# Selected values in two column halves of the array, four products in a row, with the probabilities added up on GpSimd

## The chip, the cores and the metric

The kernel runs on all 8 cores of one Trainium2 chip. Each core computes 256 of the 2048 rows of the output and exchanges nothing with the others. The metric is the device time of the slowest core, in microseconds.

## The reference, cut to what matters

One layer of a decoder: an RMS norm, one combined projection, three groups of heads (retention, a short convolution, and sparse attention), an output projection and a squared-ReLU feed-forward network. The change is in the sparse attention, and there in one of its three branches, the *selected* one. Each query picks 8 blocks of 64 keys (a top-k over block scores), and attends to them causally:

```python
def masked_softmax(scores, mask):
    s = jnp.where(mask, scores.astype(jnp.float32), NEG_INF)
    p = jnp.exp(s - jnp.max(s, axis=-1, keepdims=True)) * mask
    return p / jnp.maximum(jnp.sum(p, axis=-1, keepdims=True), 1e-30)

def sel_block(args):
    ...
    p = masked_softmax(jnp.einsum('bghqd,bgqkd->bghqk', q_b, k_g), mask)
    return jnp.einsum('bghqk,bgqkd->bghqd', p.astype(v_g.dtype), v_g)
```

There are 8 query heads in 2 groups of 4; a group shares its keys and values, which are 64 wide. All numbers are 32-bit floats.

## The kernel before, in words

A core's program has three phases: the projection (to about 270 us of the profiled execution), the mixers (to about 487 us) and the output phase (w_out and the feed-forward network). The change is in the mixers alone.

A core has two tiles of 128 queries, and with 2 key groups that makes four *units*, `u` = 0 to 3. In a unit the 4 heads times 128 queries stand side by side as 512 columns. The selected branch does not gather keys. It goes over all 15 key tiles of 128 keys (units 0 and 1) or all 16 (units 2 and 3), 62 in all, and blocks that were not chosen get a score so low that the exponential is 0. For each key tile `j` there is

- `scores`: two or three TensorE products into one of two score banks (`score_ps`, lines 1793, 1795 and, on the diagonal, 1798), 128 keys x 512 columns, in the fast 32-bit form (`F32R`);
- the exponential by ScalarE (line 1419) from that bank into one of `PR` = 5 buffers `probs`;
- `values`: one product (line 1828) in full 32-bit precision that adds values x probabilities of this tile into a bank of PSUM, 66 rows x 512 columns. Rows 0 to 63 are the values; `v_s` has two more columns, of ones, so row 64 is the sum of the probabilities, the denominator of the softmax.

When a unit's tiles are through, `lift` (ScalarE, line 1402) copies the 66 rows to SBUF, `turn` (TensorE, line 1836) transposes them head by head, and `post` (VectorE, lines 1627 to 1638) divides by the denominator, gates and adds.

The order of all this is one list of steps (`Plan.steps`) that every engine walks through, each doing its own part of a step. Within it `own` holds the unit's selected steps, `ahead` what is done for later units (the window branch, the compressed branch, the top-k, and the *maxima*: products with the same keys, line 1751, that VectorE reduces to a maximum per query, line 1567). `merge` spreads one list over the other. Before the change `own` alternates: scores of tile j+1, then values of tile j. The last unit has nothing left to do ahead but a convolution on VectorE.

Semaphores: TensorE's product into a score bank waits until ScalarE has read the one before the last (`score_read`); ScalarE's exponential waits until the buffer's former contents were used by a values product (`probs_used`). GpSimd has no work in the mixers after the retention heads are done, well before unit 0 begins; in the output phase it works again.

## Time and profile before

| | us |
|---|---|
| Median of 2 runs | 701.97 (701.3 to 702.64) |
| Profiled execution, its own time | 707.03 |
| Its span, slowest core (core 4) | 705.2 |
| Spans of all cores | 693.7 to 705.2 |
| TensorE busy on core 4 | 654.5 (93%) |
| VectorE, ScalarE, GpSimd busy | 322.8, 257.7, 210.0 |
| Selected part of the mixers, from unit 0's first scores to unit 3's turn | about 357 to 485 |

The profile has one line for each group of instructions: line, engine, operation, what is written and read, count, busy time and mean duration. A product in full 32-bit precision stands in it as two records (and two weight loads, PEld), each of which streams its columns for half of the product's time. A record's duration also holds the way through the array, so two neighbouring records overlap in the listing; how long TensorE is really taken is the distance from one start to the next. PEclk is the granted TensorE clock as a share of its full speed, 1.0 for 2.4 GHz and 0.5 for 1.2 GHz.

### The profile page before, as it was taken

The page shows a single profiled execution, that of the slowest core. Times are in us where ns is not written, and L with a number is a line of the kernel's source. Part 1 is how long each engine was busy: PE and PEld are TensorE (multiplying, and loading weights), DVE is VectorE, ACT ScalarE, POOL GpSimd, SP SyncE. Part 2 cuts the span into 40 slices and gives each one's busy share as a digit, 9 for nine tenths or more (in the row PEclk, how much of TensorE's full clock was granted, in tenths as well). Part 3 has the DMA queues.
Part 4 walks back from the last instruction along what each step waited for, and adds up shares of the span by engine and source line. Part 5 has one row for each costly group of instructions (what it writes and reads, how often), then busy time and mean ns, then how long its engine had stood idle before and what let it go on. Part 6 is the DMA issues. An engine that isn't in the chain of part 4 may idle for free. (4 is left out here: it accounts for less than half of the span.)

```text
span 705.2 us, 9331 instructions; the slowest of 8 cores (693.7 to 705.2 us)
## 1 busy us (share of the span) xinstructions
PE 654.5 (93%) x3752; PEld 537.2 (76%) x3752; DVE 322.8 (46%) x546; ACT 257.7 (37%) x400; POOL 210.0 (30%) x184
## 2 busy tenths in 40 slices
PE   1899999999999998798889999997989999999997
PEld 1788998899889997565545455444889999898996
DVE  3373544353326453533664736633647433424323
ACT  4552344133223632522123434345345433334330
POOL 1662255135422525521000000000225343342522
PEclk9899999999999998667579999997999999999999
DMA  7843342433126692700000000002636556555311
GB/s 199 260 142 128 113 98 76 142 113 104 54 51 193 161 226 65 239 0 0 1 0 1 0 1 0 1 0 67 232 120 239 206 173 218 178 181 183 115 61 60
DMA packets 27019, 77.59 MB, mean 110 GB/s; under 512 B 3520, under 2 KB 10560, under 8 KB 24896
## 3 DMA queue, kind: packets, MB, share of 16 engines
q1 hardware_dynamic: 26976, 77.00, 35.5%
q8 instruction: 30, 0.49, 0.3%
q14 instruction: 13, 0.11, 0.0%
HBM read 73.84 MB, written 3.15 MB: 109 GB/s over the span
## 5 line engine op out<-in xcount | busy, mean ns | idle before, releaser
L1945 POOL TENSOR_TENSOR out_down_lo<-lasting_down_raw,out_down_hi 128x2048 fp32r<-128x2048 f32 x17 | 79.0, 4649 | 286.4 <-ACT out_down_hi L1995 286.4
L2121 PE MATMUL out_up<-out_x2T_hi,out_up_hi 128*128 128x256 f32 x256 | 73.2, 286 | 1.9 <-DVE out_x2T_lo L2064 1.9
L2121 PE MATMUL out_up<-out_x2T_lo,out_up_hi 128*128 128x256 f32 x256 | 73.2, 286 | 0.0
L2121 PE MATMUL out_up<-out_x2T_hi,out_up_lo 128*128 128x256 f32 x256 | 73.1, 286 | 0.0
L1419 ACT ACTIVATE mix_probs<-mix_score 128x512 f32<-128x512 f32 x74 | 43.9, 598 | 73.7 <-PE mix_score L1795 54.8
L1828 PE MATMUL mix_selected<-mix_probs,kept_v_s 128*66 128x512 f32 x124 | 64.2, 601 | 0.0
L1567 DVE TENSOR_REDUCE mix_part_max<-mix_maxima 128x1 f32<-128x512 f32 (+1 forms) x64 | 42.7, 674 | 38.2 <-PE mix_maxima L1751 27.3
L1995 ACT CAST out_down_hi<-lasting_down_raw 128x2048 fp32r<-128x2048 f32 x20 | 38.1, 1906 | 46.7 <-PE out_acc L2103 44.1
L730 PE MATMUL proj_ret<-kept_w_tail_hi,proj_xT_hi 128*128 128x512 f32 x128 | 52.1, 407 | 2.0 <-POOL kept_w_tail_lo L372 2.0
L730 PE MATMUL proj_ks<-proj_w_head_hi,proj_xT_hi 128*128 128x256 f32 x192 | 53.6, 279 | 0.0
L730 PE MATMUL proj_ks<-proj_w_head_lo,proj_xT_hi 128*128 128x256 f32 x192 | 53.5, 279 | 0.0
L730 PE MATMUL proj_ks<-proj_w_head_hi,proj_xT_lo 128*128 128x256 f32 x192 | 53.5, 279 | 0.0
L2121 PEld LDWEIGHTS out_up<-out_x2T_hi,out_up_hi 128*128 128x128 f32 x256 | 49.8, 194 | 2.6 <-issue 2.1
L579 DVE SCALAR_TENSOR_TENSOR proj_xT_lo<-proj_x_raw,proj_gain,proj_xT_hi 128x256 fp32r<-128x256 f32 x64 | 39.7, 688 | 25.4 <-ACT proj_xT_hi L458 25.4
L730 PE MATMUL proj_ret<-kept_w_tail_lo,proj_xT_hi 128*128 128x512 f32 x128 | 51.3, 401 | 0.0
L730 PE MATMUL proj_ret<-kept_w_tail_hi,proj_xT_lo 128*128 128x512 f32 x128 | 51.2, 400 | 0.0
L730 PE MATMUL proj_kv<-proj_xT_hi,proj_w_head_hi 128*128 128x256 f32 x128 | 37.0, 289 | 15.0 <-DVE proj_w_head_lo L571 12.4
L2075 DVE TENSOR_SCALAR out_relu<-out_up 128x512 f32<-128x512 f32 x16 | 11.1, 692 | 86.7 <-PE out_up L2121 86.7
L2121 PEld LDWEIGHTS out_up<-out_x2T_lo,out_up_hi 128*128 128x128 f32 x256 | 49.9, 195 | 0.5
L2103 PE MATMUL out_acc<-out_down_hi,out_f_hi 128*128 128x512 f32 x128 | 50.0, 391 | 0.0
L2103 PE MATMUL out_acc<-out_down_lo,out_f_hi 128*128 128x512 f32 x128 | 50.0, 390 | 0.0
L2121 PEld LDWEIGHTS out_up<-out_x2T_hi,out_up_lo 128*128 128x128 f32 x256 | 49.8, 195 | 0.0
(348 smaller groups left out, 1601.6 us busy)
## 6 DMA issues: line engine op xcount, KB each, us to landing
lasting_up_raw<-in_w_up_blocks SPq DMA_DIRECT2D x16, 1024.0 KB, 4.9
lasting_down_raw<-in_w_down SPq DMA_DIRECT2D x16, 1024.0 KB, 4.9
proj_x_raw<-in_x_chunks SPq DMA_DIRECT2D x16, 512.0 KB, 6.2
proj_x_nat<-in_x_rows SPq DMA_DIRECT2D x16, 512.0 KB, 3.7
proj_w_raw<-in_w_blocks SPq DMA_DIRECT2D x14, 512.0 KB, 6.3
lasting_down_raw<-in_w_out SPq DMA_DIRECT2D x4, 1024.0 KB, 6.3
proj_w_late<-in_w_blocks SPq DMA_DIRECT2D x6, 512.0 KB, 4.9
kept_w_early<-in_w_blocks SPq DMA_DIRECT2D x4, 512.0 KB, 15.2
```

Source lines behind the costliest of these rows:

```text
L579: sub = nc.vector.scalar_tensor_tensor(out=x_lo[:, at, c:c + CHUNK], in0=x_raw[:, half, k, :], scalar=gain[:, at:at + 1], in1=x_hi[:, at, ...
L730: mm = nc.tensor.matmul(out, left(k), right(k), start=k == 0 and n == 0, stop=k == KT - 1 and n == len(pairs) - 1)
L1419: ins = nc.scalar.activation(probs[:, p % PR, :], score_ps[n % 2][:, :], ACT.Exp)
L1567: nc.vector.tensor_reduce(dst, bank[:, 0:keys], AX_X, ALU.max).then_inc(maxima_read, 1)
L1828: mm = nc.tensor.matmul(bank[0:VROWS, :], v, probs[:, p % PR, :], start=j == tiles[0], stop=j == tiles[-1])
L1945: return sub(dn_lo[:, d % 2, :, :], dn_raw[:, d % 2, :, :], dn_hi[:, d % 2, :, :].bitcast(F32), ALU.subtract)
L1995: nc.scalar.copy(dn_hi[:, d % 2, :, :], dn_raw[:, d % 2, :, :]).then_inc(dn_hi_done, 1)
L2075: nc.vector.tensor_scalar(relu[:, :, :], ps, 0.0, None, ALU.max).then_inc(relu_done, 1)
L2103: mm = nc.tensor.matmul(acc[t * CB + c][:, :], left[:, k, rows], w[:, d % 2, k, cols], start=first and k == 0 and n == 0, stop=last and k ...
L2121: mm = nc.tensor.matmul(up_ps[n % 2][:, j * T:(j + 1) * T], w[:, n % 2, k, cols], h[:, k, :], start=k == 0 and i == 0, stop=k == KT - 1 an ...
```

## The change

1. The values product takes only the 64 columns of values (`v[:, 0:HEAD]`) and writes rows 0 to 63 of the bank for even key tiles and rows 64 to 127 for odd ones (by position in the unit's list), that is, with the left or the right 64 columns of the 128 x 128 array. Each half accumulates on its own.
2. The sums of the probabilities are no longer a row of that product: GpSimd adds the `probs` buffers of a unit up, one 128 x 512 addition a key tile after the first (58 in all), in one of two buffers `prob_sums`.
3. `lift` copies 128 rows instead of 66. `turn` is no longer 4 transposes: for each head one product of the lifted rows with two identities one above the other (`ident_twice`), which transposes and adds the two halves, and one product of `prob_sums` with two columns of ones, which adds up over the keys. It waits for GpSimd's last addition of the unit.
4. The order: `Plan.selected` puts up to six scores first and then four values in a row (`TOGETHER` = 4), again and again; the last group has three in units 0 and 1. `merge` keeps a group of four whole.
5. `PR` goes from 5 to 8, and an exponential into a buffer of the selected branch also waits until GpSimd has added its former contents.

```diff
+TOGETHER = 4
@@ class Plan
-            own = [("scores", u, SLC, keys[0])]
-            for before, j in zip(keys, keys[1:]):
-                own += [("scores", u, SLC, j), ("values", u, SLC, before)]
+            own = self.selected(u, keys)
...
-            self.steps += own[:1]
+            self.steps += own[:2]
             if u >= 1:
                 self.steps += [("turn", u - 1, SLC), ("post", u - 1, SLC)]
-            self.steps += own[1:5]
+            self.steps += own[2:5]
             if u + 1 < units:
                 self.steps += self.select(u + 1)
                 ahead = merge(self.selected_maxima(u + 1), ahead)
-            self.steps += merge(own[5:] + [("values", u, SLC, keys[-1]), ("lift", u, SLC)], ahead)
+            for step in merge(own[5:] + [("lift", u, SLC)], ahead):
+                self.steps += step if isinstance(step, list) else [step]
@@
+    def selected(u, keys):
+        steps = [("scores", u, SLC, j) for j in keys]
+        for n in range(0, len(keys), TOGETHER):
+            batch = [("values", u, SLC, j) for j in keys[n:n + TOGETHER]]
+            scores_ahead = n + TOGETHER + 2
+            steps.insert(min(scores_ahead + n // TOGETHER, len(steps)), batch)
+        return steps
@@
-    PR = 5
+    PR = 8
@@ GpSimd
+            for u in plan.units:
+                keys = plan.key_tiles(u, SLC)
+                if u >= 2:
+                    pool.wait_ge(turn_sum[SLC], u - 1)
+                for k, j in enumerate(keys):
+                    if k == 0:
+                        continue
+                    slot = plan.probs_n[u, SLC, j] % PR
+                    other = probs[:, plan.probs_n[u, SLC, keys[0]] % PR, :] if k == 1 else prob_sums[:, u % 2, :]
+                    pool.wait_ge(score_read, plan.scores_n[u, SLC, j] + 1)
+                    if plan.added_n[u, SLC, j] > 1:
+                        pool.wait_ge(probs_added, plan.added_n[u, SLC, j] - 1)
+                    nc.gpsimd.tensor_tensor(prob_sums[:, u % 2, :], other, probs[:, slot, :], ALU.add)\
+                        .then_inc(probs_added, 1)
@@ ScalarE, exponential
-                        act.wait_ge(probs_used, plan.values_n[plan.probs_by[p - PR]] + 1)
+                        last = plan.probs_by[p - PR]
+                        act.wait_ge(probs_used, plan.values_n[last] + 1)
+                        if last[1] == SLC:
+                            act.wait_ge(probs_added, plan.added_n[last])
@@ TensorE, values
+                    elif branch == SLC:
+
+                        half = tiles.index(j) % 2
+                        mm = nc.tensor.matmul(selected_ps[u % 2][half * HEAD:(half + 1) * HEAD, :], v[:, 0:HEAD],
+                                              probs[:, p % PR, :], start=j in tiles[:2], stop=j in tiles[-2:])
@@ TensorE, turn
+                    if branch == SLC:
+                        pe.wait_ge(probs_added, plan.added_n[u, SLC, plan.key_tiles(u, SLC)[-1]])
+                        for h in range(HPG):
+                            queries = slice(h * P, (h + 1) * P)
+                            nc.tensor.matmul(bank[:, h * VROWS:h * VROWS + HEAD], lifted[SLC][:, queries],
+                                             ident_twice[:, :], start=True, stop=True)
+                            mm = nc.tensor.matmul(bank[:, h * VROWS + HEAD:(h + 1) * VROWS],
+                                                  prob_sums[:, u % 2, queries], v_s[:, 0, 0, HEAD:],
+                                                  start=True, stop=True)
```

The beginning of unit 3 on TensorE (L1793 and L1795 are scores, L1798 the mask of the diagonal tile, L1836 the turn of unit 2, L1828 the values), before:

```order
L1770 MATMUL mix_score<-consts_ident_r,mix_neg_max_selected 128x128 x4
L1793 MATMUL mix_score<-consts_qa,kept_ka_s 128x512
L1795 MATMUL mix_score<-mix_qb,kept_kb_s 128x512
L1836 MATMUL mix_selected<-lasting_ident,mix_lifted_selected 128x66 x4
L1793 MATMUL mix_score<-consts_qa,kept_ka_s 128x512
L1795 MATMUL mix_score<-mix_qb,kept_kb_s 128x512
L1828 MATMUL mix_selected<-mix_probs,kept_v_s 66x512
L1793 MATMUL mix_score<-consts_qa,kept_ka_s 128x512
L1795 MATMUL mix_score<-mix_qb,kept_kb_s 128x512
L1828 MATMUL mix_selected<-mix_probs,kept_v_s 66x512
```

and the same place of the changed kernel, where these lines are 1836, 1838 and 1841 (scores), 1886 and 1888 (turn) and 1872 (values). The fence begins with the last head of unit 2's turn:

```order
L1886 MATMUL mix_selected<-mix_ident_twice,mix_lifted_selected 128x64
L1888 MATMUL mix_selected<-kept_v_s,mix_prob_sums 128x2
L1836 MATMUL mix_score<-consts_qa,kept_ka_s 128x512
L1838 MATMUL mix_score<-mix_qb,kept_kb_s 128x512
L1836 MATMUL mix_score<-consts_qa,kept_ka_s 128x512
L1838 MATMUL mix_score<-mix_qb,kept_kb_s 128x512
L1841 MATMUL mix_score<-consts_causal,consts_ident_bf 128x512
L1836 MATMUL mix_score<-consts_qa,kept_ka_s 128x512
L1838 MATMUL mix_score<-mix_qb,kept_kb_s 128x512
L1836 MATMUL mix_score<-consts_qa,kept_ka_s 128x512
L1838 MATMUL mix_score<-mix_qb,kept_kb_s 128x512
L1872 MATMUL mix_selected<-mix_probs,kept_v_s 64x512 x4
```

The values have moved from between the scores to behind them: two scores stand ahead of the turn and four behind it with no values between, then four values follow each other.

The end of unit 3 on TensorE in the changed kernel, up to the turn of unit 3 (two of its four heads) behind which the output phase begins. Before, scores and values alternate to the end and the turn is one row of 4 transposes:

```order
L1872 MATMUL mix_selected<-mix_probs,kept_v_s 64x512 x4
L1836 MATMUL mix_score<-consts_qa,kept_ka_s 128x512
L1838 MATMUL mix_score<-mix_qb,kept_kb_s 128x512
L1836 MATMUL mix_score<-consts_qa,kept_ka_s 128x512
L1838 MATMUL mix_score<-mix_qb,kept_kb_s 128x512
L1872 MATMUL mix_selected<-mix_probs,kept_v_s 64x512 x4
L1886 MATMUL mix_selected<-mix_ident_twice,mix_lifted_selected 128x64
L1888 MATMUL mix_selected<-kept_v_s,mix_prob_sums 128x2
L1886 MATMUL mix_selected<-mix_ident_twice,mix_lifted_selected 128x64
L1888 MATMUL mix_selected<-kept_v_s,mix_prob_sums 128x2
```

What moved: the last two scores stand ahead of the last four values, and eight products take the place of four transposes.

## Rows read from the trace of the kernel before

**Rows 1.** Spans and mean granted clock of the cores.
```profile
core 4: 705.2 us, clock 0.939
die 0 (median of its cores): 697.5 us, clock 0.953
```
**Rows 2.** Busy time of each engine on core 4, by unit (stretch, length, engines, PEclk).
```profile
357.00:393.00 36.00, 34.36 (x130) 18.41 (x130) 16.75 (x40) 13.46 (x29) 0.00 (x0) 0.96 0.00 1
393.00:430.00 37.00, 35.74 (x148) 19.19 (x146) 21.20 (x53) 14.73 (x31) 0.00 (x0) 1.00 0.00 1
430.00:460.00 30.00, 27.47 (x95) 13.83 (x94) 20.42 (x45) 10.72 (x18) 0.00 (x0) 1.00 0.00 1
461.00:485.00 24.00, 22.57 (x74) 10.71 (x74) 5.62 (x14) 11.30 (x19) 0.00 (x0) 1.00 0.00 0
```
**Rows 3.** TensorE's waits on core 4 between 356 and 487 us.
```profile
PE mix_score L1793 <- ACT consts_qa L1408: 3.0, 4, 0.8
PE mix_maxima L1751 <- DVE mix_part_max L1567: 1.5, 1, 1.5
```
**Rows 4.** Timeline of TensorE, a tile of unit 3 (start, duration, what).
```profile
474.72 0.80 PE L1793 MATMUL mix_score<-consts_qa,kept_ka_s 97*128 97x512 f32 x1
475.59 1.02 PE L1828 MATMUL mix_selected<-mix_probs,kept_v_s 128*66 128x512 f32 x2
...
476.69 0.39 PE L1795 MATMUL mix_score<-mix_qb,kept_kb_s 128*128 128x512 f32 x1
476.92 1.02 PE L1828 MATMUL mix_selected<-mix_probs,kept_v_s 128*66 128x512 f32 x2
```
**Rows 5.** Timeline of TensorE, the two records of a values product apart.
```profile
459.14 1.02 PE L1828 MATMUL mix_selected<-mix_probs,kept_v_s 128*66 128x512 f32 x2
459.57 0.59 PE L1828 MATMUL mix_selected<-mix_probs,kept_v_s 128*66 128x512 f32 x1
```
**Rows 6.** Timeline of TensorE at the end of unit 0 and in the turn behind it.
```profile
391.92 1.03 PE L1824 MATMUL mix_front<-consts_cmp_v,mix_probs 128*128 128x96 f32 x8
392.78 1.02 PE L1828 MATMUL mix_selected<-mix_probs,kept_v_s 128*66 128x512 f32 x2
...
395.50 0.43 PE L1836 MATMUL mix_selected<-lasting_ident,mix_lifted_selected 66*128 66x66 f32 x4
395.74 0.47 PE L1793 MATMUL mix_score<-consts_qa,kept_ka_s 97*128 97x512 f32 x1
```
**Rows 7.** Groups of ScalarE and VectorE, 356 to 487 us (busy, mean ns, idle before).
```profile
L1419 ACT ACTIVATE mix_probs<-mix_score 128x512 f32<-128x512 f32 x68 | 40.3, 598 | 65.5 <-PE mix_score L1795 54.8 <-PE mix_score L1798 10.4
L1567 DVE TENSOR_REDUCE mix_part_max<-mix_maxima 128x1 f32<-128x512 f32 x44 | 30.3, 691 | 30.9 <-PE mix_maxima L1751 25.1 <-PE mix_maxima L1756 5.5
```
**Rows 8.** Groups of GpSimd with two inputs, whole span.
```profile
L1945 POOL TENSOR_TENSOR out_down_lo<-lasting_down_raw,out_down_hi 128x2048 fp32r<-128x2048 f32 x17 | 79.0, 4649 | 286.4 <-ACT out_down_hi L1995 286.4
L372 POOL TENSOR_TENSOR proj_w_head_lo<-proj_w_raw,proj_w_head_hi 128x1024 fp32r<-128x1024 f32 x6 | 15.0, 2493 | 32.4 <-ACT proj_w_head_hi L446 32.3
L406 POOL TENSOR_TENSOR proj_r<-proj_r 128x256 f32<-128x256 f32 x14 | 10.7, 768 | 1.1
L1323 POOL TENSOR_TENSOR mix_o_sq<-mix_o_ret,mix_o_rstd 128x256 f32<-128x256 f32 x2 | 1.2, 614 | 0.2
```
**Rows 9.** Timeline of all engines, first score and turn of unit 3.
```profile
461.98 0.48 PE L1793 MATMUL mix_score<-consts_qa,kept_ka_s 97*128 97x512 f32 x1 [0.76 <-ACT consts_qa L1408]
...
462.72 0.60 ACT L1419 ACTIVATE mix_probs<-mix_score 128x512 f32<-128x512 f32 x1 [0.28 <-PE mix_score L1795]
...
463.37 1.07 PE L1828 MATMUL mix_selected<-mix_probs,kept_v_s 128*66 128x512 f32 x2
...
484.18 0.58 ACT L1402 COPY mix_lifted_selected<-mix_selected 66x512 f32<-66x512 f32 x1 [1.16 <-PE mix_selected L1828]
484.82 0.46 PE L1836 MATMUL mix_selected<-lasting_ident,mix_lifted_selected 66*128 66x66 f32 x4 [0.67 <-ACT mix_lifted_selected L1402]
```
**Rows 10.** Windows of 5 us, core 1, around the change from unit 2 to unit 3.
```profile
460.00:465.00 5.00, 3.87 (x15) 2.15 (x15) 2.24 (x8) 2.36 (x4) 0.00 (x0) 0.77 0.00 0
465.00:470.00 5.00, 5.00 (x15) 2.50 (x14) 3.57 (x9) 1.79 (x3) 0.00 (x0) 0.88 0.00 0
```

More of the change, by code:

```diff
@@ L1015, in __init__ @@
         self.probs_by = list(self.probs_n)
+        self.added_n = {}
+        adds = 0
+        for u in self.units:
+            for k, j in enumerate(self.key_tiles(u, SLC)):
+                adds += k > 0
+                self.added_n[u, SLC, j] = max(adds, adds + (k == 0))
+    @staticmethod
+    def selected(u, keys):
[5 more added lines that the diff above has]
+        return steps
     @staticmethod
@@ L1110, in mixers_phase @@
         probs = m.sb("probs", [P, PR, HPG * P])
+        prob_sums = m.sb("prob_sums", [P, 2, HPG * P])
+        ident_twice = m.sb("ident_twice", [P, HEAD])
         masks = m.sb("masks", [P, CHUNK + 3 * P])
@@ L1210, in mixers_phase @@
         probs_used = m.sem("probs_used")
+        probs_added = m.sem("probs_added")
         window_read = m.sem("window_read")
@@ L1357, in _ @@
                         nc.scalar.copy(ident_bf[:, :], ident[:, :])
+                        for rows in (slice(0, HEAD), slice(HEAD, P)):
+                            nc.scalar.copy(ident_twice[rows, :], ident[rows, rows])
                     elif piece == "high":
@@ L1401, in _ @@
                     bank = selected_ps[u % 2] if branch == SLC else window_bank(u)
-                    nc.scalar.copy(lifted[branch][0:VROWS, :], bank[0:VROWS, :]).then_inc(lift_done[branch], 1)
+                    rows = P if branch == SLC else VROWS
+                    nc.scalar.copy(lifted[branch][0:rows, :], bank[0:rows, :]).then_inc(lift_done[branch], 1)
                 elif kind == "row":
@@ L1825, in _ @@
                                                   start=h == 0, stop=True, skip_group_check=True)
-                    else:
-                        bank = selected_ps[u % 2] if branch == SLC else window_bank(u)
-                        mm = nc.tensor.matmul(bank[0:VROWS, :], v, probs[:, p % PR, :],
+                    elif branch == SLC:
+                        half = tiles.index(j) % 2
+                        mm = nc.tensor.matmul(selected_ps[u % 2][half * HEAD:(half + 1) * HEAD, :], v[:, 0:HEAD],
+                                              probs[:, p % PR, :], start=j in tiles[:2], stop=j in tiles[-2:])
+                    else:
+                        mm = nc.tensor.matmul(window_bank(u)[0:VROWS, :], v, probs[:, p % PR, :],
                                               start=j == tiles[0], stop=j == tiles[-1])
@@ L1834, in _ @@
                     bank = selected_ps[u % 2] if branch == SLC else window_bank(u)
-                    for h in range(HPG):
-                        mm = nc.tensor.transpose(bank[:, h * VROWS:(h + 1) * VROWS],
-                                                 lifted[branch][0:VROWS, h * P:(h + 1) * P],
-                                                 ident[0:VROWS, 0:VROWS])
+                    if branch == SLC:
[7 more added lines that the diff above has]
+                                                  start=True, stop=True)
+                    else:
+                        for h in range(HPG):
+                            mm = nc.tensor.transpose(bank[:, h * VROWS:(h + 1) * VROWS],
+                                                     lifted[WIN][0:VROWS, h * P:(h + 1) * P],
+                                                     ident[0:VROWS, 0:VROWS])
                     mm.then_inc(turn_sum[branch], 1)
```

## The prediction

> **What bounds the kernel now.** First the spans: core 4 ends last, 705.2 us, over 7 us behind the median of die 0 [rows 1]; the profiled execution took 707.0 us, 5.0 more than the median of the runs, 702.0. All cores run the same program, so I work out a difference and subtract it from 702.0. Then the busy time by unit: in the four stretches in which the selected branch runs TensorE is busy 34.4 of 36, 35.7 of 37, 27.5 of 30 and 22.6 of 24 us, with the clock granted at 1.0 almost throughout; VectorE is busy half of it, ScalarE 37 to 47%, GpSimd not at all [rows 2]. What TensorE waits for is short: 3.0 us for the row of maxima at the four beginnings of units, 1.5 us once for VectorE [rows 3]. So this stretch is bound by TensorE, and work taken off it is worth its time until another engine is late.
>
> What a tile costs stands in the timeline: in unit 3 values follow values by 476.92 - 475.59 = 1.33 us [rows 4]. The next scores start at 475.59 + 0.86; the two records of a values product are 459.57 - 459.14 = 0.43 us apart [rows 5], so a product holds TensorE for 2 x 0.43 = 0.86 us, and the two fast score products for the other 0.47. 62 values products are 53 us, on 66 of the array's 128 columns.
>
> **The change, part by part.**
>
> *The products.* Instructions go in order, and a product's two records use the same half of the array, so they can't overlap each other. The second record of one product can overlap the first of the next, if that sits in the other half. Then n products in a row take n + 1 slots of 0.43 us instead of 2n: four take 2.15 instead of 3.44 us, three 1.72 instead of 2.58. Units 0 and 1 have three fours and a three, 3 x 3 + 2 = 11 slots each; unit 2 has four fours, 12. That is 34 x 0.43 = **-14.6 us**. Unit 3 would save 12 slots more, but ends on another engine (below). No row of before shows two products at once: the ends are 0 saved and full overlap, both rivals below. I take the middle since the order within a product is certain and nothing in the rows speaks against halves working side by side.
>
> *The turn.* Four transposes held TensorE from 395.50 to 395.74, 0.24 us. Now there are eight full-precision products, 16 records, each with its own 128-column weight load. The nearest row is the compressed branch's product: 8 such records in 392.78 - 391.92 = 0.86 us, 0.107 each [rows 6]. So 16 x 0.107 = 1.72 us, 1.48 more than before; the low end, 0.06 a record as in the transposes, gives 0.7 more. Units 0 to 2 are turned inside the stretch: 3 x 1.48 = **+4.4 us**. The wider lift costs nothing: ScalarE's time goes by the 512 columns.
>
> *Scores without values between.* The chain of one score bank is: scores start, exponential starts 462.72 - 461.98 = 0.74 us later, takes 0.60, and 0.05 after its end TensorE goes on (463.37) [rows 9]. With two banks a third score in a row starts 1.39 us after the first, not 0.94: 0.45 lost at each opening of units 0 to 2, +1.35. Between the groups scores alternate with maxima, 0.47 + 0.24 = 0.71 us a pair, against VectorE's 0.69 and ScalarE's 0.60 [rows 7]: just even, so I put 0.1 us on each of nine gaps. Together **+2.2 us**.
>
> *Switching* from the whole array to halves and back, 12 groups in units 0 to 2, 24 times. No row has it. A fast score record lasts 0.39 us though its columns stream in 0.235 (half of 0.47) [rows 4]; the 0.16 left is the way through the array, and is what a switch costs if the array must run empty. Low end 0, high end twice that, 0.32. I take 0.16: 24 x 0.16 = **+3.8 us**. The Trainium skill, TensorEngine Tiling (Array Packing), Key Properties, says just that: changing the tiling mode drains TensorE. By that rule the term stands, without it the sum would be 3.8 us lower.
>
> *GpSimd's additions.* 58 of 128 x 512 with two inputs. A 128 x 256 one took 0.61 to 0.77 us, a 128 x 1024 one 2.49, a 128 x 2048 one 4.65 [rows 8]; between and beyond them 512 columns give 1.24 to 1.42, I take 1.34, and 0.08 from one to the next (1.1 us over 14 in the same rows): 1.42 us a tile. Units 0 to 2 last 30 to 38 us for 14 or 15 additions of 20 to 21 us: hidden. Unit 3 is not. Counted from its first score T, before its turn started at 484.82 - 461.98 = T + 22.8 [rows 9]. Now TensorE would be there earlier: two scores and unit 2's turn 2.7, four scores with their waits 2.5 and a mask 0.2, four values 2.15, twice (2.46 + 2.15), two scores and four values 3.1, lift 0.8: T + 20.7. GpSimd starts when the second exponential is done, T + 2.0, and needs 15 x 1.42 = 21.3: T + 23.3. So the turn is 0.5 us later than before, and 1.48 longer: **+2.0 us** (-0.3 at 1.24 an addition, +3.3 at 1.42). Eight buffers are enough: tile 15's exponential needs addition 7, done by T + 12.
>
> *Hidden:* building the identities, two small copies of ScalarE ahead of unit 0, where it has time; 64 instead of 66 weight columns.
>
> Sum: -14.6 + 4.4 + 2.2 + 3.8 + 2.0 = -2.2 us, **699.8 us**. Its own range: with the low ends of turn, switch, gaps and additions -14.6 + 2.1 + 1.4 + 0 - 0.3 = -11.4, 690.6; with the high ones (switch 7.7, additions 3.3) +3.0, 705.
>
> **The rivals.**
>
> *No overlap* (the other side). Full-precision records go one after another, whichever half they use. Then nothing is saved, and the order and the turn are paid. Units 0 to 2: 4.4 + 1.35 + 3.8 = 9.6. Unit 3 on TensorE: 2.7 + 2.7 + 3.44 + 2 x (2.46 + 3.44) + 0.94 + 3.44 + 0.8 and eight switches 1.3 = T + 27.1, 4.3 late, and the longer turn 1.5. Together +15.4, **717 us**. It decides by the length of a group of four: from about 3 us on there is no gain. For it: no product of before runs beside another, so no row vouches for it. Against it: nothing shared shows, since weight loads and products use other paths already (PEld beside PE). Chance 0.24.
>
> *Whole products overlap*, and switching is free. If the even tile's two records run wholly beside the odd one's, four take 1.72 us, three 1.72: 44 slots saved, -18.9 + 4.4 + 2.2 + 2.0 = -10.3, **692 us**. It asks that the queue start a record of the other half past one that waits. The skill's page TensorE: Matmul & The Clock Gate, Packing small matmuls, has column tiles start 4 ns apart and 2.38 times the rate for three; no run here shows it yet, and by this rule the time would be this rival's. Chance 0.17.
>
> *The clock falls at the beginnings of units.* Core 1 already has it: at the change to unit 3, with TensorE busy 3.87 of 5 us, the granted clock was 0.77 and then 0.88 [rows 10]: 2.3 + 1.2 = 3.5 us at 1.2 GHz, of which half, 1.7 us, is lost. Now behind the same wait comes a turn of 1.7 us of small products. Three such falls: +5.2 on the forecast, **705 us**. Core 4 kept 1.0 with about the same idle time, which speaks against. Chance 0.13.
>
> Left over, 0.04: additions far above 1.42 us beside VectorE, or a clock at half for longer. The skill's GPSIMD Engine Reference, Key points, names contention with VectorE's instructions of two SBUF inputs; those are few in this stretch, so the sum stays.
>
> **How the numbers follow.** Forecast 0.42, 699.8 us. About 2% (14 us, 688 to 716) is what a measurement of this kernel can tell from no change. Over 2% slower needs no overlap with its terms in full, most of 0.24, and the left-over: 0.14. Over 2% faster needs full overlap and the low ends besides: 0.05. Within: 0.81. The range 690 to 716 takes in the forecast's own, the clock and full overlap, and leaves out about half of no overlap and the lowest corner.
>
> **What would show it.** In a group of four the records' starts: 0.43 apart with the third starting together with the second is the forecast; eight starts 0.43 apart is no overlap; the first and third together is full overlap. The gap from the record ahead of a group, and behind it, gives the switch. The turn: 16 records in 1.7 us. GpSimd: about 1.34 us an addition; in unit 3 back to back, and TensorE waiting some 2.5 us for it ahead of the last turn. ScalarE as the releaser of scores at the openings, about 0.45 each. The forecast is wrong if groups are longer than 2.4 us, or if unit 3's turn waits for the lift and not for GpSimd.

## The result, and the profile after

The changed kernel took **721.21 us** (median of 11 runs, 719.92 to 726.19), the kernel before beside it 702.71 us (701.3 to 709.18): ratio 1.0258, 95% interval 1.0228 to 1.0288. It is slower, by 18.5 us; forecast were 2 us less. The profiled execution took 726.95 us. (Ratios below leave out runs that the chip disturbed, which are many in the later comparisons.)

Spans and granted clocks of the changed kernel's cores, against [rows 1]:

```profile
core 2: 725.2 us, clock 0.913
...
die 0 (median of its cores): 711.3 us, clock 0.939
die 1 (median of its cores): 716.6 us, clock 0.929
```

Core 2 ends 20.0 us later than core 4 did before. The ledger below goes from one unit's row of maxima to the next, then from the last turn to the output phase's first product; it adds up to 19.7 of these 20.0 us, so the rest of the program is nearly unchanged. Core 2 is the slowest; on five of the others unit 2 takes 37.2 to 38.1 us.

| us | unit 0 | unit 1 | unit 2 | unit 3 to its turn | turn to output |
|---|---|---|---|---|---|
| before, core 4 | 38.4 | 36.6 | 30.7 | 24.2 | 2.6 |
| after, core 2 | 36.2 | 39.5 | 41.8 | 29.0 | 5.7 |

The same stretches by engine (start:end, length, then busy us and instructions of PE, PEld, DVE, ACT, POOL, then granted clock), which answer to [rows 2]:

```profile
354.00:390.00 36.00, 32.17 (x133) 17.15 (x132) 20.63 (x47) 14.13 (x30) 17.83 (x14) 0.91 0.00 1
390.00:430.00 40.00, 37.13 (x165) 21.20 (x164) 22.35 (x51) 14.52 (x31) 17.79 (x14) 0.91 0.00 1
430.00:472.00 42.00, 31.25 (x106) 16.90 (x106) 24.69 (x50) 11.30 (x19) 19.50 (x15) 0.76 0.00 0
472.00:506.00 34.00, 27.16 (x101) 16.49 (x101) 13.30 (x19) 10.18 (x18) 19.82 (x15) 0.77 0.00 1
```

TensorE now idles 10.8 of 42 us in unit 2, and the clock that was near 1.0 is 0.76 and 0.77 in the two last units. What TensorE waits for there, against [rows 3] (in all, times, longest):

```profile
PE mix_maxima L1794 <- DVE mix_part_max L1610: 7.8, 2, 7.6
PE mix_selected L1886 <- POOL mix_prob_sums L1361: 4.2, 1, 4.2
PE mix_score L1836 <- ACT consts_qa L1448: 3.4, 5, 0.8
PE mix_maxima L1794 <- DVE consts_qa L1620: 1.9, 2, 0.9
PE mix_score L1813 <- DVE mix_neg_max_selected L1536: 1.7, 2, 1.3
```

The longest wait, 7.6 us, was 1.5 before; the 4.2 us for GpSimd is new. Yet the products do better than forecast. A group of four in the timeline: the first two of its eight records, then all eight, and what follows:

```profile
374.23 0.65 PE L1872 MATMUL mix_selected<-mix_probs,kept_v_s 128*64 128x512 f32 x2
...
374.23 1.94 PE L1872 MATMUL mix_selected<-mix_probs,kept_v_s 128*64 128x512 f32 x8
...
376.09 1.07 PE L1875 MATMUL mix_selected<-mix_probs,kept_v_w 128*66 128x512 f32 x2
```

From its start to the next product is 376.09 - 374.23 = 1.86 us, four slots of 0.43 and 0.14. The first two records start within 0.01 us of each other (0.65 us for both, 0.64 for one), and so do the later ones pair by pair: two whole products run beside each other. That is the rival *whole products overlap* in its mechanism, and none of its time.

**Where the 7.6 us come from.** VectorE computes the convolution (lines 1517 to 1529) in unit 2, and again with the same result in unit 3, in both kernels. Its instructions now fall among GpSimd's additions. VectorE, then GpSimd, on core 2:

```profile
453.40 0.69 DVE L1517 TENSOR_TENSOR mix_conv_u<-kept_conv_in 128x516 f32<-128x516 f32 x1
454.12 1.13 DVE L1519 TENSOR_SCALAR mix_conv_u<-mix_conv_u,kept_conv_flag 128x4 f32<-128x4 f32 x1
455.29 0.35 DVE L1523 TENSOR_SCALAR mix_conv_sum<-mix_conv_u,kept_conv_taps 128x256 f32<-128x256 f32 x1
...
458.48 1.24 DVE L1523 TENSOR_SCALAR mix_conv_sum<-mix_conv_u,kept_conv_taps 128x256 f32<-128x256 f32 x1
...
461.52 1.29 DVE L1610 TENSOR_REDUCE mix_part_max<-mix_maxima 128x1 f32<-128x512 f32 x2
```
```profile
453.63 1.60 POOL L1361 TENSOR_TENSOR mix_prob_sums<-mix_prob_sums,mix_probs 128x512 f32<-128x512 f32 x1
...
458.31 1.26 POOL L1361 TENSOR_TENSOR mix_prob_sums<-mix_prob_sums,mix_probs 128x512 f32<-128x512 f32 x1
```

An addition runs from 453.63 to 455.23. The 128 x 4 instruction that starts within it has next to nothing to do, took 0.23 us before, and now ends at 455.25, with the addition. The next one starts between two additions and takes its old 0.35 us; the same line at 458.48 meets the addition from 458.31 to 459.57 and ends at 459.72. So VectorE doesn't run slower: it stands still until the addition is over. The instruction at 453.40 started ahead of an addition and kept its 0.69 us; there the addition took 1.60 us where others take 1.27. The convolution took 4.5 us before (447.61 to 452.15) and takes 8.1 now (453.40 to 461.49); the reduction that TensorE waits for stands behind it. These 3.6 us are not the whole growth of the wait from 1.5 to 7.6 us: without the additions it is still 4.0 us (below), so the other 2.5 come with the order. This is what the Trainium skill, SBUF — State Buffer, Who interferes with whom, describes as a lock held for a whole instruction, with the second engine blocked; the trace agrees, with 1.13 us for 0.23. The reductions, with one input, from PSUM, keep their 0.69 us beside additions.

### The profile page after: what moved, and what is told of

It is laid out like the page before. It is cut to its first block and busy times, and to the rows that moved or that the text cites. A ratio compares the mean times of both kernels' runs of the same rounds, so it can differ in the third digit from the quotient of the medians.

```text
span 725.2 us, 9545 instructions; the slowest of 8 cores (704.1 to 725.2 us)
## 1 busy us (share of the span) xinstructions
PE 658.6 (91%) x3800; PEld 543.9 (75%) x3800; DVE 335.3 (46%) x546; ACT 257.4 (35%) x402; POOL 284.7 (39%) x242
## 5 line engine op out<-in xcount | busy, mean ns | idle before, releaser
L1361 POOL TENSOR_TENSOR mix_prob_sums<-mix_prob_sums,mix_probs 128x512 f32<-128x512 f32 x54 | 69.9, 1294 | 49.9 <-ACT mix_probs L1462 45.1
L2052 ACT CAST out_down_hi<-lasting_down_raw 128x2048 fp32r<-128x2048 f32 x20 | 38.1, 1906 | 53.6 <-PE out_acc L2160 44.4
L579 DVE SCALAR_TENSOR_TENSOR proj_xT_lo<-proj_x_raw,proj_gain,proj_xT_hi 128x256 fp32r<-128x256 f32 x64 | 39.5, 684 | 27.6 <-ACT proj_xT_hi L458 27.5
L730 PE MATMUL proj_kv<-proj_xT_hi,proj_w_head_hi 128*128 128x256 f32 x128 | 36.9, 289 | 15.1 <-DVE proj_w_head_lo L571 12.4
L2160 PE MATMUL out_acc<-out_down_hi,out_f_lo 128*128 128x512 f32 x128 | 49.8, 389 | 0.0
```

The source lines that it names most:

```text
L579: sub = nc.vector.scalar_tensor_tensor(out=x_lo[:, at, c:c + CHUNK], in0=x_raw[:, half, k, :], scalar=gain[:, at:at + 1], in1=x_hi[:, at, ...
L730: mm = nc.tensor.matmul(out, left(k), right(k), start=k == 0 and n == 0, stop=k == KT - 1 and n == len(pairs) - 1)
L1361: nc.gpsimd.tensor_tensor(prob_sums[:, u % 2, :], other, probs[:, slot, :], ALU.add)\
L2052: nc.scalar.copy(dn_hi[:, d % 2, :, :], dn_raw[:, d % 2, :, :]).then_inc(dn_hi_done, 1)
L2160: mm = nc.tensor.matmul(acc[t * CB + c][:, :], left[:, k, rows], w[:, d % 2, k, cols], start=first and k == 0 and n == 0, stop=last and k ...
```

## The experiments

Each is the changed kernel ("after") or the one before with the edits that are named. Of each the ratio to the kernel before, with its 95% interval. Of two such ratios the difference is known to some 3 us at best, and to 5 or more where an interval is wide. "Units" are the stretches of the ledger above.

**The convolution once.** In the plan: `else [("compress", 0, "convolution")] * (u + 1 == units)`, so that it runs in unit 3 alone.

> The changed kernel, but the convolution on VectorE is computed once, in unit 3, and not in unit 2 as well (both kernels compute it twice, with the same result). Theory 1 (VectorE's instructions collide with GpSimd's additions, and TensorE then waits 7.6 us for the maxima and goes on at half clock): the wait in unit 2 disappears together with most of the clock fall behind it, 8 to 11 us less than the changed kernel, 710 to 713 us. Theory 2 (the wait stands in for another that comes right behind it, or the clock falls there anyway because of the order and the turns): less than 4 us gained, 717 to 721 us.

Measured: 709.25 us, ratio 1.0114 (1.0071 to 1.0157): by the medians 12 us of the 18.5, by the ratios 10, go with an edit that removes 4.5 us of work. Unit 2 takes 27.7 to 32.1 us instead of 37.2 to 41.8.

**The control, the same edit in the kernel before.**

> The kernel before, but the convolution, which it computes in unit 2 and again with the same result in unit 3, only in unit 3. Theory 1 (the convolution in unit 2 is what VectorE is late for): the 1.5 us that TensorE waited for a partial maximum there go, and the time is 700 to 701.5 us, ratio about 0.998. Theory 2 (VectorE had slack there, the wait is short because the next engine is right behind): 702 to 703. Either way this says how much of the 12 us that the same edit gave the changed kernel has to do with the change: nearly all, if this is under 2 us.

> The kernel before with the convolution only in unit 3, once more, beside e16 on the same chip. Its first timing gave a ratio of 0.979 with only three runs in it, where the ledger of units shows 1.7 us less in unit 2 and nothing else. Theory 1 (only the wait in unit 2 went): ratio 0.996 to 0.998. Theory 2 (a disturbed comparison aside, something beyond unit 2 got shorter): 0.99 or less.

Measured: 0.9793 (0.9726 to 0.9861) with three runs, then 0.9927 (0.9869 to 0.9984) with five. In the second, unit 2 takes 29.0 us on all eight cores, against 30.7, and the other units what they took; the clock was granted at 1.00 from 355 to 475 us on core 0. The mean span of the eight cores, the median over the runs, is 693.9 us against 697.0, over the same runs as the ratio (in the first comparison 692.9 against 696.9, so that its 0.9793 overstates the gain). So it is 3 to 5 us, of which unit 2 has 1.7. Another 2 lie in the output phase, which neither theory names: from its first product to the end six cores take 215.7 to 215.9 us, where six of the kernel before take 217.3 to 217.9. The clock differs there: over the first 50 us (core 0) it is 0.87 in the kernel before and 0.97 here. All of it is clearly less than 12 us. Of the kernels that compute the right result this one has the lowest ratio, and it owes nothing to the change.

**GpSimd's additions left out** (`prob_sums` a constant, so the output lacks the denominators).

> The changed kernel without GpSimd's 58 additions: the sums of the probabilities are left out, a constant stands in their place, so the softmax is divided by a wrong number. Everything else is as in the changed kernel. Theory 1 (the additions cost time twice, by slowing VectorE in the convolution and by being late for the last turn): the convolution takes 4.5 us again, TensorE waits about 2 us for it instead of 7.6, and not at all for GpSimd ahead of the last turn (4.2 us now); with the clock behind them 10 to 15 us less, 706 to 711 us. Theory 2 (clock and turn are the cause and the additions run beside all else): 716 us or more.

Measured: 1.0106 (1.0065 to 1.0148), by the ratios 11 us less than after, by the medians 13. TensorE's longest wait (core 0) is 4.0 us, where theory 1 had 2:

```profile
PE mix_maxima L1779 <- DVE mix_part_max L1595: 4.3, 2, 4.0
```

VectorE's groups of the convolution, with and without the additions (busy, mean ns), first after, then this kernel:

```profile
L1526 DVE SCALAR_TENSOR_TENSOR mix_conv_sum<-mix_conv_u,kept_conv_taps,mix_conv_sum 128x256 f32<-128x256 f32 x8 | 9.4, 1170 | 0.3
L1523 DVE TENSOR_SCALAR mix_conv_sum<-mix_conv_u,kept_conv_taps 128x256 f32<-128x256 f32 x4 | 3.2, 801 | 0.1
L1519 DVE TENSOR_SCALAR mix_conv_u<-mix_conv_u,kept_conv_flag 128x4 f32<-128x4 f32 x2 | 2.3, 1126 | 0.1
```
```profile
L1511 DVE SCALAR_TENSOR_TENSOR mix_conv_sum<-mix_conv_u,kept_conv_taps,mix_conv_sum 128x256 f32<-128x256 f32 x8 | 3.9, 485 | 0.3
L1508 DVE TENSOR_SCALAR mix_conv_sum<-mix_conv_u,kept_conv_taps 128x256 f32<-128x256 f32 x4 | 1.4, 353 | 0.1
L1504 DVE TENSOR_SCALAR mix_conv_u<-mix_conv_u,kept_conv_flag 128x4 f32<-128x4 f32 x2 | 0.5, 230 | 0.1
```

The kernel before has 485, 353 and 229 ns. That GpSimd's additions are what stretches them is shown.

**The new order alone**: groups of four and eight buffers, but whole-array products, the old turn, no additions.

> The order of the changed kernel (six scores ahead, groups of four values) and its eight buffers, but values products of 66 columns on the whole array, the sums as row 64 of them, no additions on GpSimd and the old turn of four transposes. Theory 1 (the order by itself costs only short waits for ScalarE at the openings of the units, and the clock stays near full): 703 to 707 us, clock in the stretch from 356 to 485 us at 0.96 or more. Theory 2 (the order makes the clock fall: long rows of one kind, more waits at the changes of units): 711 us or more, with the clock of the stretch below 0.93.

Measured: ratio 1.0222 (1.0186 to 1.0258). Theory 1 fell: the order by itself costs 16 us, where the prediction has 2.2. Its waits (core 0, the mixers):

```profile
PE mix_maxima L1777 <- DVE mix_part_max L1593: 4.3, 2, 4.0
PE mix_maxima L1777 <- DVE consts_qa L1603: 2.8, 3, 1.2
PE mix_score L1819 <- ACT consts_qa L1433: 2.7, 4, 0.8
PE mix_score L1796 <- DVE mix_neg_max_selected L1519: 1.7, 2, 1.3
```

VectorE's rows together are 8.8 us, against 1.5 + 1.2 + 0.4 = 3.1 for the same three tiles before. Units 0 to 3 take 40.2, 39.9, 36.9 and 27.1 us (core 5), so every unit is 2 to 6 us longer. The wait of 4.0 us stands in unit 2 with the convolution, and no addition runs here.

**Which part of the order.** The same with one convolution, and the same with groups of two (`TOGETHER = 2`), with two convolutions and with one:

> The new order alone (groups of four values, whole-array products, old turn, no additions), which took 718.3 us, with the convolution only in unit 3. Theory 1 (the order costs through the maxima, which stand back to back between groups and leave VectorE no slack: the wait of 4.0 us ahead of a maximum in unit 2 is one of several): 4 to 6 us less, 713 us, and units 0 and 1 stay 2 to 3 us longer than before. Theory 2 (most of the 16 us is this one wait with the low clock behind it): 705 to 708 us.

> The new order alone as in e4 (whole-array products of 66 columns, old turn, no additions; that took 718.3 us, ratio 1.022), but with groups of two values in place of four. Theory 1 (the order costs by the length of its groups: maxima and scores pile up between them and TensorE waits for VectorE): half of the loss goes, ratio 1.010 to 1.013. Theory 2 (the loss is in the scores issued two ahead and in the two convolutions, whatever the group): ratio 1.018 to 1.022.

> The order in groups of two alone (e14: whole-array products, old turn, no additions; ratio 0.9975) with the convolution only in unit 3. Theory 1 (the gain of one convolution is the wait in unit 2, as in the kernel before): as the kernel before with one convolution, ratio 0.990 to 0.994, thus 3 to 5 us under e12, which overlaps its products. Theory 2 (with more scores ahead VectorE is late elsewhere): 0.996 to 0.998.

Measured: fours with one convolution 1.0173 (1.0100 to 1.0246), units 39.9, 30.9 and 25.8: 6 us less in unit 2, but unit 1 as long as ever. The ratio's interval is wide; by the units it is 7 us less than with two convolutions. Pairs **0.9975** (0.9915 to 1.0035), units 38.7, 37.4, 30.2, 24.5: nothing that the ratio can tell is lost, and 1 us by the units. Pairs with one convolution 0.9981 (0.9944 to 1.0018). The waits of pairs (core 2), and below them the windows of the mixers, pairs then fours:

```profile
PE mix_score L1820 <- ACT consts_qa L1434: 2.3, 3, 0.8
...
PE mix_maxima L1778 <- DVE mix_part_max L1594: 1.9, 1, 1.9
PE mix_maxima L1778 <- DVE consts_qa L1604: 1.4, 2, 0.9
```
```profile
352.00:477.00 125.00, 116.21 (x433) 60.70 (x433) 63.09 (x147) 47.06 (x93) 0.00 (x0) 1.00 0.00 1
```
```profile
355.00:491.00 136.00, 120.33 (x423) 61.23 (x421) 60.57 (x143) 46.01 (x91) 0.00 (x0) 0.96 0.00 1
```

So it is the length of the group, or the number of scores ahead of it: the same edit takes these from six to four, and no run separates the two. The reading that fits the waits, argued and not shown by itself: while four values run, 3.4 us in that kernel, VectorE and ScalarE get nothing new; then scores and maxima come in a row, faster than VectorE reduces them, and TensorE waits. The clock is lower as well, 0.96 against 1.00.

**No overlap**: all products in the left half of the array (`half = 0`).

> The changed kernel with every values product in the left half of the array, so that nothing can overlap; the turn is the same, with zeros in the lifted rows of the right half. Theory 1 (products of two halves run fully beside each other, and this gives back about 1.6 us a group): a group of four takes 3.4 us instead of 1.8; the stretch has more work and fewer or shorter clock falls, so the whole is 5 to 20 us above the changed kernel, 726 to 741 us. Theory 2 (the overlap is worth little, because TensorE waits for the others anyway): within 5 us of the changed kernel, 716 to 726 us.

Measured: ratio 1.0527 (1.0494 to 1.0561): the overlap is worth 19 us, near the 44 slots x 0.43 = 18.9 us that *whole products overlap* counts for units 0 to 2. (Unit 3 gives 3.3 us of it, 32.3 against 29.0.) A group of four, core 2:

```profile
380.88 3.65 PE L1875 MATMUL mix_selected<-mix_probs,kept_v_s 128*64 128x512 f32 x8
384.46 0.50 PE L1797 MATMUL mix_maxima<-kept_ka_s,consts_qa 96*128 96x512 f32 x1
```

From its start to the next product it takes 3.58 us, against 1.86.

**The turn**, in four pieces between scores, and, with one convolution, each turn's products issued twice:

```diff
-                        for h in range(HPG):
+                        for h in [*range(HPG), *range(HPG)]:
```

> The changed kernel with the turn of the selected branch cut into its four heads, one behind each of the next unit's second to fifth scores, instead of all 16 records in a row. The work is the same. Theory 1 (the 16 short records in a row, behind the waits at the change of units, are what lets the clock fall to half; between scores they don't): fewer falls in the 15 us behind each change of units, and the waits for ScalarE at the openings are filled; 3 to 7 us less than the changed kernel, 714 to 718 us. Theory 2 (the clock falls because of the waits ahead of the turn, or anyway): within 2 us of the changed kernel, 719 to 723 us.

> The changed kernel with one convolution (e1, ratio 1.0114), and each turn's eight products issued twice over (the same result). Theory 1 (a turn costs its 1.75 us of the full clock and in unit 3 3.4 us at half): 3 x 1.75 + 3.4 = 8.7 us more, ratio about 1.024. Theory 2 (small products bring the clock down for longer, so that the score and values behind them run at half too): 12 us or more, ratio over 1.028. Theory 3 (a turn that follows a wait runs in time that was idle): under 6 us.

Spread: 1.0420 (1.0331 to 1.0510), 11 us worse than after; both theories missed. TensorE's second wait gives a part of it:

```profile
PE mix_maxima L1796 <- DVE mix_part_max L1612: 7.6, 1, 7.6
PE mix_maxima L1796 <- DVE consts_qa L1622: 7.5, 3, 3.9
```

`post` moves behind the last piece, VectorE does it later, and the next unit's selection (line 1622) is behind it: 7.5 us instead of 1.9, thus 5.6 of the 11 us; the rest is not accounted for. Twice: 1.0326 (1.0210 to 1.0442) against 1.0114, some 15 us (13 by the mean span of the cores) for four more turns, each 1.71 us at full clock (383.58 to 385.29 on core 0 of after; 391.25 to 394.74 for two in a row). On core 3 the turn between units 1 and 2 starts at 433.05, and the clock is at 0.50 until beyond 445:

```profile
430.00:435.00 5.00, 3.88 (x18) 3.52 (x19) 4.49 (x18) 2.36 (x4) 0.98 (x1) 0.74 0.02 3
435.00:440.00 5.00, 5.00 (x25) 5.00 (x25) 0.34 (x2) 0.00 (x0) 0.29 (x1) 0.50 0.00 0
440.00:445.00 5.00, 4.06 (x11) 2.27 (x11) 2.03 (x6) 1.79 (x3) 3.06 (x3) 0.50 0.00 0
```

Theory 2 is nearest in time, though the intervals don't exclude the 8.7 us of theory 1. But in this place the clock fell ahead of the turn: the score product at 432.63 already takes 0.63 us, where it takes 0.39 at full clock.

**Unit 3's additions on VectorE.**

> The changed kernel with the 15 additions of unit 3 on VectorE, which has little to do there, instead of GpSimd. Theory 1 (the last turn waits 4 to 5 us for GpSimd, which needs 1.3 us an addition): an addition takes 0.7 us on VectorE, the convolution of unit 3 is no longer slowed, TensorE waits for nothing but the lift ahead of the last turn: 4 to 6 us less, 715 to 717 us. Theory 2 (VectorE, which also has the convolution there, becomes late in its turn): 719 us or more, with TensorE waiting for VectorE's additions ahead of the last turn.

Measured: 1.0246 (1.0179 to 1.0314), which the interval does not tell from after: the wait of 4.2 us for GpSimd ahead of the last turn becomes one of 3.1 us for VectorE. The three together, one convolution, spread turn and these additions:

> The three together: convolution once, turn spread, unit 3's additions on VectorE. If the causes are separate (theory 1 of each), the gains add up: 12 for the convolution, 3 to 7 for the turn, 4 to 6 for the additions: 698 to 703 us. If they all act through the same falls of the clock, one of them gives most and the others little: 706 to 710 us.

Measured: 1.0279 (1.0183 to 1.0376), from two runs, and so no better than after; that the spread turn eats what the others give fits this, but nothing separates them.

**Pairs in column halves**, with two convolutions, with one, and with unit 3's additions on VectorE too:

> The changed kernel with groups of two values products instead of four (four scores ahead). Theory 1 (both records of an even tile's product run beside those of the odd one's, so two in a row already overlap in full, and the smaller groups leave fewer scores in a row): a group of two takes 0.95 us, the waits at the openings and for VectorE between the groups get shorter, 708 to 715 us. Theory 2 (only neighbouring records overlap, n + 1 slots for n products): a group of two takes 1.3 us, 31 groups x 0.4 us more than in fours give 722 us or more, less what the order gives back.

> The changed kernel with groups of two values in place of four and the convolution only in unit 3. Groups of four with two convolutions took 721, with one 709, groups of two with two convolutions 714 us. Theory 1 (the order's cost and the wait for the convolution are separate): the two gains add up in part, 702 to 705 us. Theory 2 (both shorten the same wait in unit 2, 6.1 us in pairs against 7.6 in fours): 707 to 709 us, as with fours.

> The same as e12 (pairs, one convolution), and unit 3's 15 additions on VectorE in place of GpSimd. Theory 1 (TensorE's wait of 5.8 us for GpSimd ahead of the last turn is on the path and VectorE can follow TensorE): 4 us less than e12, about 699 us, below the kernel before. Theory 2 (VectorE has the convolution and the additions in unit 3 and is late itself, as with fours, where it gave 2 us): 0 to 2 us less than e12.

Measured: 1.0144 (1.0076 to 1.0213), **0.9982** (0.9903 to 1.0062) and 1.0010 (0.9957 to 1.0064). A pair and what follows take 401.45 - 400.44 = 1.01 us in the timeline, two slots and 0.15, so its overlap is full as well. Units 0 to 3 and the end, with one convolution: 37.1, 36.3, 28.6, 26.1, 5.7 (core 2); the kernel before with one: 38.5, 36.6, 29.0, 24.2, 2.6. What units 0 to 2 gain, 2.1 us, is less than the 5.0 that unit 3 and its turn lose. With unit 3's additions on VectorE the wait ahead of the last turn is 3.3 us instead of 5.8 and the mixers are 3 us shorter (core 0), but the output phase takes 218.5 us instead of 216.1, and the ratio shows nothing. TensorE's waits in e12 (core 2) begin with

```profile
PE mix_selected L1887 <- POOL mix_prob_sums L1362: 5.8, 1, 5.8
```

**The same without the additions, and with unit 3 as before.**

> Pairs in column halves with one convolution (e12, ratio 0.998), with GpSimd's 58 additions left out and the turn multiplying a constant tile. Theory 1 (GpSimd costs e12 its wait of some 5 us ahead of the last turn, and little beside one convolution): 4 to 6 us less than e12, ratio 0.990 to 0.993, no better than e18, so that overlap and long turn cancel. Theory 2 (TensorE would not be ready much sooner, the clock takes what the wait gives): 0 to 2 us less than e12. Theory 3 (the overlap is worth more than the long turn, and only GpSimd hides it): under 0.988, below e18.

> Pairs and one convolution (e12), but unit 3 as in the kernel before: scores and values in turn, whole-array products of 66 columns, four transposes, and no additions of GpSimd in it. Theory 1 (in unit 3 the change only costs: wait for GpSimd 5.8 us, long turn 3.1 us more, against 12 slots saved): 4 to 6 us less than e12, ratio about 0.992, and 0 to 1 us from the kernel before with one convolution. Theory 2 (the overlap in unit 3 pays for its tail): as e12, ratio 0.998.

Measured: 0.9900 (0.9852 to 0.9947) and 1.0000 (0.9950 to 1.0050). Without the additions (and so without denominators) unit 3 takes 21.0 us on half of the cores, its end 4.1: GpSimd costs pairs 6 us by the ratios and 7 by the units, theory 1. Against the same order with whole-array products and the old turn (0.9981) the overlap with its long turn then gains 6 us; against the kernel before with one convolution (0.9927) the intervals show nothing. With unit 3 as before, theory 1 fell: it takes 25.5 to 28.8 us, not 24.2. On core 0 the turn of unit 2 starts at full clock, and the clock falls within it:

```profile
447.63 0.41 PE L1893 MATMUL mix_selected<-mix_ident_twice,mix_lifted_selected 128*128 128x64 f32 x2
447.89 0.34 PE L1895 MATMUL mix_selected<-kept_v_s,mix_prob_sums 128*128 128x2 f32 x2
448.08 0.52 PE L1893 MATMUL mix_selected<-mix_ident_twice,mix_lifted_selected 128*128 128x64 f32 x2
448.39 0.53 PE L1895 MATMUL mix_selected<-kept_v_s,mix_prob_sums 128*128 128x2 f32 x2
448.79 1.95 PE L1882 MATMUL mix_selected<-mix_probs,kept_v_s 128*66 128x512 f32 x2
```

The values product behind it has records of nearly twice their length (1.95 us against 1.07 for the same first product of unit 3 in [rows 9]). In the kernel before with one convolution, which has the same wait of 0.76 us there and four transposes of 0.25 us, the clock stays at 1.00 on all eight cores; in the kernel before it fell there on cores 1 and 6 (core 1: [rows 10]).

The nearest pair of runs for the turn is the order in pairs with one convolution and no additions, with whole-array products and four transposes, and with halves and the long turn. Their unit 2, core 2 of each, in this order:

```profile
424.00:452.00 28.00, 26.77 (x94) 13.86 (x93) 16.96 (x40) 10.39 (x18) 0.00 (x0) 1.00 0.00 1
419.00:447.00 28.00, 27.15 (x110) 14.00 (x109) 16.62 (x38) 10.39 (x18) 0.00 (x0) 0.88 0.00 1
```

In the second the clock falls within the turn at the unit's beginning: its last product of two columns lasts 0.54 us, the three before it 0.34.

## Why the prediction was wrong, point by point

- **The products, -14.6 us.** Direction right, size low: 19 us by the run without overlap. The forecast had each product's second record overlap only the next one's first; the records show both products of a pair side by side, 1.86 us a group of four and not 2.15. One reading is off without harm: the next scores are listed from 476.05 on, not from 475.59 + 0.86, but a product does hold TensorE for 0.86 us, as four in a row take 3.44 us in the order alone (370.29 to 373.73, core 4). The step that failed is the judgement between rivals: *whole products overlap* had 0.17 and was the truth. *No overlap* came nearest in time, 717 us, and nothing of its mechanism occurred: that nearness is luck. The Trainium skill, TensorE: Matmul & The Clock Gate, Packing small matmuls, has products in different column tiles run at the same time, with starts about 4 ns apart; the trace agrees, with starts within 0.01 us at 374.23, for full 32-bit products too.
- **Switching, +3.8.** A group has 0.14 us over its four slots, and ahead of it a gap grows by 0.10: from a score product to the group it is 0.33 us, and to a whole-array product 476.92 - 476.69 = 0.23 [rows 4].

```profile
491.59 0.40 PE L1838 MATMUL mix_score<-mix_qb,kept_kb_s 128*128 128x512 f32 x1
491.92 1.94 PE L1872 MATMUL mix_selected<-mix_probs,kept_v_s 128*64 128x512 f32 x8
```

  That is 0.24 us a group, 12 groups in units 0 to 2, 2.9 us: a little under the term. The Trainium skill, TensorEngine Tiling (Array Packing), Key Properties, says that a change of mode drains TensorE; the trace agrees with a cost at each change, 0.24 us for a group's two changes.
- **Scores without values between, +2.2: the largest miss.** The order in fours costs 16 us. The step "just even, so I put 0.1 us on each of nine gaps" took mean times (0.71 us a pair on TensorE, 0.69 on VectorE) for a stretch in which VectorE first stands idle for a group and then also has the selection, the row of maxima and the convolution between its reductions. On average it kept up; in bursts it didn't. "VectorE is busy half of it" is an average too: its share is 23 to 68%, and in unit 2, where the longest wait arose, it was busy 20.42 of 30 us [rows 2]. In pairs the order cost nothing that the ratio can tell.
- **VectorE beside GpSimd.** "Those are few in this stretch, so the sum stays" is the sentence that failed. The convolution has 18 of some 170 instructions between 350 and 505 us, 12 of them with two inputs from SBUF, but in unit 2 they stand together in front of a reduction that TensorE waits for, where VectorE has least slack. The 6 of the TENSOR_SCALAR kind, with one tensor input, were stretched as well (line 1519 from 0.23 to 1.13 us). The blocking puts 3.6 us on that wait. All that the additions cost, with GpSimd's tail and the clock, is 11 us, against 2.0 in the sum. It stood in the left-over, at 0.04.
- **The turn, +4.4.** Its length was right, 1.71 us at full clock for 1.72. What it left out is the clock: units 2 and 3 ran at 0.76 and 0.77. *The clock falls at the beginnings of units* (0.13, +5.2) was true as an addition to the forecast, and too small. In pairs the clock falls within the long turn, and the order without long turns had 1.00 throughout. In fours the turn is not the only cause. At the beginning of unit 3 the changed kernel (core 2) is slow 1.3 us ahead of the turn, with 0.63 us for a score product of 0.39, and the order alone, with four transposes, has a clock of 0.96:

```profile
473.99 0.63 PE L1838 MATMUL mix_score<-mix_qb,kept_kb_s 128*128 128x512 f32 x1
...
475.27 0.52 PE L1886 MATMUL mix_selected<-mix_ident_twice,mix_lifted_selected 128*128 128x64 f32 x2
```

  What the clock costs alone was not separated; turns twice over put some 15 us on four turns of 1.71.
- **GpSimd's tail, +2.0.** The length of an addition was near, 1.46 us each in unit 3 (20.44 us for the last 14, core 0) for 1.42. That the last turn waits for it was right, 4.2 us instead of 2.5. What failed is the start:

```profile
476.24 1.27 POOL L1361 TENSOR_TENSOR mix_prob_sums<-mix_probs 128x512 f32<-128x512 f32 x1 [5.33 <-ACT mix_probs L1462]
480.45 3.17 POOL L1361 TENSOR_TENSOR mix_prob_sums<-mix_prob_sums,mix_probs 128x512 f32<-128x512 f32 x2 [2.94 <-ACT mix_probs L1462]
```

  The second addition needs the third exponential, its scores stand behind the turn of unit 2, and that ran at half clock: 2.9 us lost on a chain with no slack. The forecast had the additions back to back from the first on. And the turn itself, behind a wait of 4.2 us, takes 3.4 us (501.01 to 504.4) at 1.2 GHz, so that the way from it to the output is 5.7 us for 2.6.
- **Hidden work** was hidden, and eight buffers were nearly enough: ScalarE waited once, 1.6 us, for a values product to free one.

In sum, by ratios and of about 703 us, along kernels that differ by one part each: the order in fours +16; column halves and the long turn on top of it -8 (the changed kernel without additions, 1.0106, against the order alone, 1.0222); GpSimd's additions on top of that +11 (1.0258 against 1.0106). Within the -8 the overlap has -19, which leaves +11 for the switching (2.9 us) and the turn with its clock. Each part is known to 3 us or so, and they don't add strictly: one convolution less takes 10 to 12 us off the whole, and 3 (by the ratios) to 7 (by the units) off the order alone. How the +11 of the additions divides between blocking, the wait ahead of the last turn and the clock stays open, as the clock falls near the same waits.

## What to carry to other kernels

Ask of an engine that keeps up on average whether it keeps up in bursts: groups as short as the overlap needs (two here: 1.01 us a pair) kept the overlap in full, and their order cost nothing that the ratios can tell. Before giving work to GpSimd, look for VectorE instructions with two SBUF inputs, or of the TENSOR_SCALAR kind, in the same stretch, and ask which of them stands ahead of something awaited; each can cost up to an addition's length, whatever its own size. And small products behind a wait are to be priced with the clock around them, not by their length alone.

## What the runs showed of the hardware that was not expected

- A 128 x 4 VectorE instruction took 1.13 us in place of 0.23 beside a GpSimd addition, ending with it.
- Full 32-bit products in the left and right 64 columns overlap entirely: 1.86 us for four from the first start to the next product, against 3.58 when all are in one half.
- Going from the whole array to the halves and back showed about 0.24 us a group, 0.10 of it ahead of the group.
- The granted clock fell from 1.0 to 0.5 within a turn of small products (448.08 above). Four transposes in the same place left it at 1.0 on all eight cores of the kernel before with one convolution, and on six of the eight of the kernel before.
